# The low parts of the attention's output tiles on VectorE in place of GpSimd

## The diff under test

The seven subtractions of GpSimd are taken out of its list. VectorE has them at the end of its turns 40 to 46, one in each, behind the bias of unit n, the weights of unit n-2 and the piece of the sub-norm, and it keeps the eighth where it was. The semaphore of GpSimd's rests goes, and TensorE waits for tile i on VectorE's counter instead.

```diff
+        def o_rest(i):
+            c = O_ORDER[i]
+            v.wait_ge(sm["o_hi"], i + 1)
+            ve.tensor_tensor(h_lo[:, c, :], qk_t[:, c if c < DIFF_HEADS else 4 + c, :], h_hi[:, c, :].bitcast(F32), ALU.subtract).then_inc(
+                sm["o_lo"], 1)
+
@@ VectorE's loop over the turns
             if 2 <= n <= len(units) + 1:
                 unit_weights(n - 2)
             sub_step(sub)
+            if O_FROM < n < O_FROM + KT:
+                o_rest(n - O_FROM - 1)
             for k in later:
                 ahead(k)
-        v.wait_ge(sm["o_hi"], KT)
-        ve.tensor_tensor(h_lo[:, O_ORDER[-1], :], qk_t[:, 4 + O_ORDER[-1], :], h_hi[:, O_ORDER[-1], :].bitcast(F32),
-                         ALU.subtract).then_inc(sm["o_lo"], 1)
+        o_rest(KT - 1)
@@ GpSimd's loop over the turns
-        given = 0
         for n in range(len(units) + UNITS_AHEAD):
-            if n >= O_FROM and given < len(O_ORDER) - 1:
-                c = O_ORDER[given]
-                given += 1
-                po.wait_ge(sm["o_hi"], given)
-                src = qk_t[:, c, :] if c < DIFF_HEADS else qk_t[:, 4 + c, :]
-                ge.tensor_tensor(h_lo[:, c, :], src, h_hi[:, c, :].bitcast(F32), ALU.subtract).then_inc(sm["o_lo_pool"], 1)
@@ what TensorE waits for
-    o_event = {c: (sm["o_lo_pool"], i + 1) for i, c in enumerate(O_ORDER[:-1])} | {O_ORDER[-1]: (sm["o_lo"], 1)}
+    o_event = {c: (sm["o_lo"], i + 1) for i, c in enumerate(O_ORDER)}
```

More of the change, by code:

```diff
@@ L135, in program @@
     semaphores("ffn_g ffn_silu ffn_u ffn_m f_hi f_lo x_ffn x_norm v_out qk_out lam lam_exp score_mm biased neg_max prob "
-               "mapped turn_mm turned value_mm o_out sub_sq sub_mm sub_var sub_root sub_inv sub_out o_hi o_lo o_lo_pool x_att x_out")
+               "mapped turn_mm turned value_mm o_out sub_sq sub_mm sub_var sub_root sub_inv sub_out o_hi o_lo  x_att x_out")
     banks = [ctx.enter_context(nc.psum_tensor(f"bank{i}", [P, S], F32)) for i in range(8)]
```

## What the kernel has to compute

```python
qa, ka, va, qb, kb, vb = jnp.split(h @ w_in, ...)
oa = diff_attention(qa, ka, va, lam, bias)          # 4 heads, two maps each, 512 columns in all
oa = rmsnorm_2(oa, subln_gain) * (1.0 - lam0)
ob = dilated_attention(qb, kb, vb, bias)            # 8 heads, one map each, 512 columns
mixed = jnp.concatenate([oa, ob], axis=-1)
x = x + mixed @ w_out
x = x + 0.5 * swiglu(rmsnorm_2(x, ffn2_norm), w_gate, w_up, w_down)
```

## Where the time went without the edit

| what | value |
|---|---|
| time, median of 3 runs | 2621.78 us (2621.7 to 2623.86) |
| the profiled execution's own time | 2622.03 us |
| its span | 2620.2 us |
| TensorE busy | 2554.3 us (97%) |
| VectorE busy | 1873.1 us (71%) |
| ScalarE busy | 976.1 us (37%) |
| GpSimd busy | 566.1 us (22%) |
| the seven subtractions on GpSimd (L1794), first and last start | 2170.5 and 2192.0 |
| the eighth on VectorE (L1695), start | 2206.4 |

### Profiler output for the unedited kernel

One profiled execution on the slowest core, in us unless ns is written; L12 is line 12 of the kernel. 1 busy time (PEld: TensorE's weight loads), 2 busy tenths in 40 slices (PEclk: granted clock), 3 DMA queues, 4 the chain that ended last, 5 costly groups with the idle time before them and its releaser, 6 DMA issues. The chain is left out here.

```text
span 2620.2 us, 31953 instructions
## 1 busy us (share of the span) xinstructions
PE 2554.3 (97%) x12285; PEld 2154.8 (82%) x12285; DVE 1873.1 (71%) x3424; ACT 976.1 (37%) x1313; POOL 566.1 (22%) x431
## 2 busy tenths in 40 slices
PE   6999999999999999999999999999999998999997
PEld 4777799899999888888888887888887655888886
DVE  7997899898994778888888897554333777544423
ACT  3233333336773333333333335322223444422221
POOL 0000155451001444444433331000011212000000
PEclk9999999999999999999999999999999999999999
DMA  8422544746667899999999993223233311222231
GB/s 293 174 94 94 192 131 139 151 152 218 241 233 260 310 331 329 332 335 329 349 395 390 390 388 118 97 97 97 97 97 111 91 54 49 89 97 97 97 100 45
DMA packets 165879, 503.16 MB, mean 192 GB/s; under 512 B 17312, under 2 KB 60960, under 8 KB 163936
## 3 DMA queue, kind: packets, MB, share of 16 engines
q1 hardware_dynamic: 102320, 304.60, 34.3%
q0 software_dynamic: 39648, 140.30, 15.5%
q10 hardware_dynamic: 23760, 56.22, 5.9%
HBM read 458.15 MB, written 42.89 MB: 191 GB/s over the span
## 5 line engine op out<-in xcount | busy, mean ns | idle before, releaser
L348 PE MATMUL bank<-h_hi,w_hi 128*128 128x512 f32 (+1 forms) x2336 | 871.7, 373 | 12.5 <-POOL w_lo L1721 3.4
L350 PE MATMUL bank<-h_hi,w_lo 128*128 128x512 f32 (+1 forms) x2336 | 855.3, 366 | 0.0
L349 PE MATMUL bank<-h_lo,w_hi 128*128 128x512 f32 (+1 forms) x2336 | 854.8, 366 | 0.0
L1162 DVE TENSOR_TENSOR w_lo<-raw,w_hi 128x1024 fp32r<-128x1024 f32 x423 | 519.9, 1232 | 369.6 <-ACT w_hi L758 366.6
L758 ACT CAST w_hi<-raw 128x1024 fp32r<-128x1024 f32 x480 | 502.5, 1049 | 625.3 <-PE bank L350 565.1
L348 PEld LDWEIGHTS bank<-h_hi,w_hi 128*128 128x128 f32 x2336 | 440.0, 188 | 77.9 <-issue 9.2
L349 PEld LDWEIGHTS bank<-h_lo,w_hi 128*128 128x128 f32 x2336 | 439.9, 188 | 52.2 <-issue 1.0
L350 PEld LDWEIGHTS bank<-h_hi,w_lo 128*128 128x128 f32 x2336 | 439.1, 188 | 52.1
L348 PE MATMUL bank<-w_hi,act_hi 128*128 128x512 f32 x768 | 303.3, 395 | 3.1 <-DVE act_lo L1478 2.7
L350 PE MATMUL bank<-w_hi,act_lo 128*128 128x512 f32 x768 | 299.4, 390 | 0.0
L349 PE MATMUL bank<-w_lo,act_hi 128*128 128x512 f32 x768 | 299.3, 390 | 0.0
(11 more groups left out here) (244 smaller groups left out, 2780.8 us busy)
## 6 DMA issues: line engine op xcount, KB each, us to landing
raw<-expert_u_dram SPq DMA_DIRECT2D x128, 512.0 KB, 4.7
raw<-expert_v_dram SPq DMA_DIRECT2D x128, 512.0 KB, 8.2
raw<-ffn_gate_up_dram SPq DMA_DIRECT2D x88, 512.0 KB, 3.3
raw<-w_in_dram SPq DMA_DIRECT2D x52, 512.0 KB, 3.4
raw<-ada_w_dram SPq DMA_DIRECT2D x48, 512.0 KB, 5.4
g_scratch<-stage ACTq DMA_DIRECT2D x12, 2048.0 KB, 6.9
g_tile<-g_scratch SPq DMA_DIRECT2D x16, 1536.0 KB, 16.5
raw<-ffn_down_dram SPq DMA_DIRECT2D x44, 512.0 KB, 3.3
```

The costliest lines, as they stand in the source:

```text
L348: te.matmul(out, a_hi, b_hi, start=start, stop=False)
L349: te.matmul(out, a_hi, b_lo, start=False, stop=False)
L350: te.matmul(out, a_lo, b_hi, start=False, stop=stop).then_inc(sm["blocks"], 1)
L1162: ve.tensor_tensor(w_lo[:, k % SPLIT_SLOTS, :], raw[:, i % RAW_SLOTS, :], w_hi[:, k % SPLIT_SLOTS, :].bitcast(F32), ALU.subtract).then_inc ...
```

## Expected

The prediction took TensorE as the engine the chain of waits follows, with VectorE behind it in turns 40 and 41. It summed 2621.8 + 4.5 (late subtractions) + 1.2 (clock) = 2627.5 us, range 2624.5 to 2630.5.

## On the chip

Run time stayed within half a per cent, up by 0.15%.

The changed kernel took 2625.55 us (median of 17 runs, 2623.68 to 2629.92), the kernel before 2621.78 us beside it (17 runs). The ratio is 1.0015 with a 95% interval of 1.0008 to 1.0021: slower by 0.15%, which is 3.8 us, and between 2.1 and 5.5 us by the interval.

What follows compares the result with a forecast made beforehand.

Steps and rivals of the forecast that it cites:

- The term for the first two subtractions: Subtractions at the ends of VectorE's turns 40 and 41 make TensorE late on the first two tiles, 4.5 us in all.
- The handover of 0.04 us: Time added to each subtraction's 0.69 us at the ends of VectorE's late turns before TensorE can go on.
- The later subtractions hide: After VectorE's turn 41 its turns have no long reciprocal, TensorE leads again, and the later subtractions add nothing.
- The term for the clock: TensorE's new gaps may lower its granted clock; slow matmuls add 2 to 3 us, about even odds, counted as 1.2 us.
- two gaps of about 2 us: TensorE's two new waits, for the subtractions ending VectorE's turns 40 and 41, about 2 us each.

## Review

### Why the prediction was right, and which of its sizes were off

**The main cause.** VectorE was already behind TensorE in turns 40 to 42, and the change puts the subtractions at the ends of just these turns, so TensorE waits for them. It started on the second tile of the attention's output 12.76 us after its scores of turn 40, against 8.36 us in the profile before. The same 12.76 us came in two executions. None of it is given back: the stretch from the scores of turn 40 to TensorE's first matmul on the eighth tile took 39.27 us against 34.91 us.

**The term for the first two subtractions, forecast as 4.5 us, was right.** It came from the ends of VectorE's turns 40 and 41, set back by one and by two subtractions, against the times at which TensorE had taken the tiles. Measured: 4.4 us, against the same profile of the kernel before. (The handover of 0.04 us that the sum uses stands in the trace, but not in the rows that the prediction names for it.) With only the first two subtractions on VectorE and the other five back on GpSimd, the kernel was still slower by 0.16% (0.07 to 0.26%).

**It isn't the amount of work.** Seven subtractions of 0.63 us are 4.4 us too, so the sum alone could not tell the two readings apart. The runs do: with all seven on VectorE but each at the start of its turn, the stretch grew by 1.84 us in place of 4.36. The whole times of these two kernels, 0.11% and 0.15% above the kernel before, are too close to tell them apart; the waits in the traces do. With the fourth to seventh alone on VectorE, the time was that of the kernel before (ratio 1.0002, 0.9993 to 1.0012), and from the third tile to the eighth every kernel took 23.40 to 23.47 us.

**"The later subtractions hide" was right for the change, and its reason was partly wrong.** The prediction had VectorE behind through turn 41 only. With the third to seventh on VectorE and the first two on GpSimd, TensorE waited for the third one and the stretch grew by 2.1 us. In the changed kernel this wait is covered by the two before it. The step that was read too quickly is the end of VectorE's turn 42: the kernel before ends it at 2185.18, when TensorE had been at the third tile since 2183.72.

**The term for the clock, 1.2 us as even odds of 2 to 3 us, was the right kind of term; its size stays open.** The prediction had two gaps of about 2 us and slow matmuls on top of them. In the changed kernel's first profile TensorE waited 2.19 and 0.73 us: the clock fell to 0.50 for about 3 us after the first wait, and the slow matmuls took up time that TensorE would have waited for the second tile. They cost nothing, since VectorE was last there: with matmuls whose result nobody uses put into the first wait, and the clock at 1.00, the stretch was the same (39.29 against 39.27 us). In a second execution it fell at the second wait, where nothing covers it, and cost 1.6 us. So a fall costs only what is left of it behind the second wait. That loss was 1.6 us in one execution of the changed kernel and nothing in the other; two executions give no odds.

**The total**, 5.7 us forecast and 3.8 us measured (2.1 to 5.5 us), puts the time inside the stated range; but the loss of 0.15% is under 0.2%, for which the prediction had given 0.43, and 0.54 for more. A part of the difference may be that the kernel before pays for the clock too. Two kernels do the same work as it does up to the second tile, the one with only the fourth to seventh and the one with the third to seventh on VectorE, and TensorE needed 9.33 and 9.53 us for it in place of 8.36. Against these the two late subtractions cost 3.4 and 3.2 us and not 4.4, so that the 4.5 us came out to a tenth is in part luck: the one profile of before that it was read from, and then measured against, is the fastest of these three. The changed kernel doesn't pay for this slower way, because VectorE ends last there. In its second execution TensorE came to the first tile later and waited 1.12 us in place of 2.19, and the second tile still started after 12.76 us. How often the kernel before meets the slower case wasn't measured, so this part is argued, not shown.

### What to carry to other kernels

Before an operation moves to another engine's list, look for when that engine ends the work ahead of it, beside when the consumer takes the result: an engine that is 71% busy on average can be the late one in just those few turns. Here the price of the move was the largest of these delays, not their sum. Once the first two were paid they hid the third, so undoing them alone showed a smaller wait in their place. The operations that came late belonged where they were, and four of seven could be moved for nothing that the runs could measure.

### What the runs showed of the hardware

**A GpSimd subtraction holds up some VectorE operations.** In the kernel before, a scaling of 128x256 on VectorE took 1.25 us while a subtraction of GpSimd ran from 2187.32 to 2188.59; without one beside it the same shape took 0.35 us in the kernel after. A reciprocal of 128x256 took 1.75 us beside a GpSimd subtraction and without. The timeline of the kernel before, then of the kernel after:

```profile
2187.32 1.27 POOL L1794 TENSOR_TENSOR h_lo<-qk_t,h_hi 128x512 fp32r<-128x512 f32 x1 [0.36 <-ACT h_hi L1076]
2187.48 1.25 DVE L1650 TENSOR_SCALAR probs<-probs,stat 128x256 f32<-128x256 f32 x1
```

```profile
2187.86 0.35 DVE L1650 TENSOR_SCALAR probs<-probs,stat 128x256 f32<-128x256 f32 x1
```

The change takes this away and gains nothing by it, as VectorE has slack in these turns. The Trainium skill, page "SBUF — State Buffer", section "SBUF: two separate sides", calls the pair of ports that the two engines share "an exclusive lock, not a bandwidth split". The trace agrees for this scaling, which began 0.16 us after GpSimd's subtraction and ended 0.14 us after it; the reciprocal shows that not every VectorE operation is held up.

**The clock's fall has another length and place from one execution to the next.** After a wait of TensorE of 2.19 us it was at its lower level for about 3 us in one execution of the changed kernel; in the other it stayed at 1.00 after a wait of 1.12 us, and read 0.74 and 0.69 in the two windows of 3 us at and after a wait of 2.06 us. With the first two subtractions alone on VectorE it read 0.50, 0.50 and 0.62 in three windows after a wait of 2.54 us. The length of the wait alone doesn't settle it: all eight profiled kernels have the same wait of 2.05 us ahead of the eighth tile, and behind it the clock fell to 0.50 in two of them, those with the third to seventh and with the fourth to seventh on VectorE, and stayed at 1.00 in six. The Trainium skill, page "TensorE: Matmul & The Clock Gate", section "What's actually happening", says that the count of slow matmuls differs from run to run of the same kernel; the two executions of the changed kernel agree with that, 0 against 1.6 us of loss. By the spread of these executions, one profile of a stretch is good to about 2 us here (an estimate), unless the matmul rows are read beside the granted clock.
